# Four staging buffers, other entry waits of two attention stages, and two projection units in the last memory slots

## The chip, the cores and the metric

The kernel runs on one NeuronCore of a Trainium2 chip. TensorE (PE in the profile), VectorE (DVE), ScalarE (ACT), GpSimd (POOL) and SyncE (SP) each work through an instruction stream of their own, in order, and wait for one another on semaphores. The metric is the device time of one execution in microseconds (us); less is better.

## The reference

One layer of a decoder trunk with three parallel attention branches, run on a prompt of 512 tokens and on 8 sample tokens that share the weights:

```python
def branch_inputs(x, g_norm, w_in):
    h = rms_norm(x, g_norm) @ w_in
    qa, ka, va, za, qkv_b, zb, qm, zm, gates = jnp.split(h, IN_SPLIT_POINTS, axis=-1)
...
def merge_branches(x, o_a, o_b, o_m, za, zb, zm, gates, w_proj_a, w_proj_b, w_proj_m, w_out):
    p_a = (o_a.reshape(b, t, A_WIDTH) * jax.nn.silu(za)) @ w_proj_a
    p_b = (o_b.reshape(b, t, B_WIDTH) * jax.nn.silu(zb)) @ w_proj_b
    p_m = (o_m.reshape(b, t, M_WIDTH) * jax.nn.silu(zm)) @ w_proj_m
    g = jax.nn.sigmoid(gates).reshape(b, t, N_BRANCH, D_MODEL)
    mixed = g[:, :, 0] * p_a + g[:, :, 1] * p_b + g[:, :, 2] * p_m
    return x + mixed @ w_out
```

`o_a` is a differential attention with 4 heads, `o_b` a sliding-window attention in three dilated groups, `o_m` an attention into 256 memory tokens. For the prompt the keys and values come from `h`; the samples attend to caches as well, whose rows are gathered from HBM. The outputs are the two normalised results and the new keys and values of every branch, in rows by token.

## The kernel before

The input projection dominates. Its weights come in chunks of 256 columns. A chunk is loaded into `w_raw` (three buffers, SP's queue), ACT rounds it into `w_hi` (`hi_split`), DVE takes the rest into `w_lo` (`lo_split`), and PE multiplies high by high, low by high and high by low parts. A chunk is four **units** of PE work: a unit is 24 matmuls of 260 columns (8 slices of K, three products each) into one PSUM bank `pj`, which ACT then evacuates (`evacuate_unit`).

`SEQ` writes the order of the chunks out by hand, in six parts. Between the parts stand two attention stages. `attention("A")` has 16 softmax units; `attention("BM")` has 16 units of the windowed branch and 8 of the memory branch. Each stage is a loop over **slots** on every engine. In slot s PE computes `scores(s)`, `values(s - 3)` and `transposes(s - 2)` (one slot later for stage A); DVE does the maximum (`biased_max`), then `normalise(s - 1)`, and multiplies outputs by their gate (`gate_output`); ACT does `exps(s)` and `copy_probs(s - 2)`, which brings the transposed probabilities from PSUM to SBUF for `values`. So the memory part of stage BM is slots 16 to 23, and slots 24 to 26 only finish. The table `SLOTS` says in which slots PE also runs one projection unit (three chunks lie inside each stage). `VISITS` puts one sample's `sample_values` into slots 3, 6, ... 24: PE multiplies that sample's probabilities by cached values which POOL has loaded (`load_values`), and accumulates in `pj[1]`. While stage BM runs, units use `pj[0]` alone.

The results that must be stored by token are transposed in **staging jobs** beside the units (table `BESIDE`): PE transposes into one of two halves of `ps[0]` (`nat_job`), ACT copies to the SBUF buffer `stage` (`stage_job`), SP stores it to HBM (`store_rows`) and POOL copies the values into `v_b` (`copy_job`). Before, `stage` has two buffers, so job J waits until the store of job J - 2 has landed. The last chunk before stage BM carries five jobs, the last of them (8 rows) behind the chunk's last unit.

`narrow` is a separate buffer that holds cached values of even samples (`load_values`); nothing else uses it before.

The order in which PE enters a stage is set by waits in its own stream: before stage A it waits until the last projection unit is evacuated, before stage BM for that and for the last staging job. In slot 1 of stage BM it computes the samples' transposed probabilities (`samples_probs_b`), for which DVE must have made `g_b` (`samples_norm`), and the first `transposes` of the stage waits until DVE has copied them (`s_sev`).

Of the kernel before, what the change touches and what calls it, by code (L numbers as in the profile page):

```python
# [27 lines left out]
NS = 8  # L28
# [37 lines left out]
def build_kernel(nc, ins, outs):  # L66
    f32, f32r, i32 = mybir.dt.float32, mybir.dt.float32r, mybir.dt.int32
    ACT = mybir.ActivationFunctionType
# [43 lines left out]
    with ctx:  # L112
# [187 lines left out]
        s_pc = sem("nat_copied")  # L300
        s_out = [sem(f"stage_stored{i}") for i in range(2)]
        s_S = sem("scores")
# [83 lines left out]
        U0 = [0]  # L386
# [59 lines left out]
        PC = [0]  # L446
        OUTC = [0, 0]
        OUT_AT = []
        for J, (_, _, _, stores, copies) in enumerate(JOBS):
            PC.append(PC[-1] + len(copies))  # L450
            OUTC[J % 2] += 16 * len(stores)
            OUT_AT.append(OUTC[J % 2])

# [20 lines left out]
        for J, (n, *_) in enumerate(JOBS):  # L474
            BESIDE.setdefault((n + 1, 2 + seen[n] if n == 1 else 4 * seen[n] // 5), []).append(("job", J))
            seen[n] += 1
# [31 lines left out]

        SLOTS = {"A": [0, 1, 2, 4, 6, 8, 10, 12, 14, 16, 17, 18], "BM": [1, 3, 5, 7, 9, 11, 13, 15, 17, 20, 22, 24]}
        LAST_SLOT = {"A": OA_UNITS + 3, "BM": OB_UNITS + OM_UNITS + 2}  # L510
# [35 lines left out]
        def _(sp):  # L546
# [31 lines left out]
            def store_rows(n):  # L578

                for J in (i for what, i in beside(n) if what == "job"):  # L580
                    _, rows, _, stores, _ = JOBS[J]
                    for dst, a, b in stores:
                        wait_staged(sp, J)
                        sp.dma_start(dst, stage[0:rows, J % 2, a:b]).then_inc(s_out[J % 2], 16)

# [14 lines left out]
        def _(pool):  # L600
# [12 lines left out]
            def copy_job(J):  # L613
                _, rows, _, _, copies = JOBS[J]
                if not copies:
                    return
                wait_staged(pool, J)
                for dst, a, b in copies:
                    pool.tensor_copy(dst, stage[0:rows, J % 2, a:b]).then_inc(s_pc, 1)

            def load_ring(k):
# [5 lines left out]
                for J in range({"A": J_QA, "M": J_QM, "B": J_QM}[kind] - 1, {"A": J_QA, "M": J_QM, "B": J_QB}[kind]):  # L627
                    pool.wait_ge(s_out[J % 2], OUT_AT[J])
                if kind == "A":
# [60 lines left out]
            pool.wait_ge(s_nat, NJ)  # L690
            pool.memset(own_b, 0.0).then_inc(s_ownb, 1)
            for b in range(NS):
                load_values(b)
# [44 lines left out]
        def _(pe):  # L738
# [136 lines left out]
            def transposes(u):  # L875
                br, p, q = attn_slot(u)
                pe.wait_ge(s_cb, u + 1)
                pe.wait_ge(s_te, u)
                if u == OA_UNITS:
                    pe.wait_ge(s_sev, 3)  # L880
                for k in range(q + 1 if br == "A" else 4):
                    to = (1, 0, 2, 3)[k] if br == "B" else k
                    last = pe.transpose(pt_bank[:, 128 * to:128 * to + 128], sc[br][u % len(sc[br])][:, 128 * k:128 * k + 128], ident[:, :])  # L883
                last.then_inc(s_T, 1)

            def values_pair(u):
# [5 lines left out]
                if pair == 0:  # L892
                    pe.wait_ge(s_pc, PC[NJ])
                else:
                    pe.wait_ge(s_ob, pair)
# [42 lines left out]
            def attention(which):  # L938
                a, b = RANGES[which]
                late = TURNED[which]  # L940
                for s in range(a, b + late + 1):
                    if s < b:
                        scores(s)
                    if which == "BM" and s == a + 1:
                        samples_probs_b()
                    unit_first = which == "A" and s - a in FILL[which]
                    visit = VISITS.get(s - a) if which == "BM" else None
                    sample_first = visit is not None and s - 3 >= a + OB_UNITS
                    if unit_first:
                        project_unit(*FILL[which][s - a])  # L950
                    if sample_first:
                        sample_values(visit)
                    if a <= s - late - 1:
                        values(s - late - 1)
                    if visit is not None and not sample_first:
                        sample_values(visit)
                    if s - a in FILL[which] and not unit_first:
                        project_unit(*FILL[which][s - a])
                    if a <= s - late < b:
                        transposes(s - late)  # L960
# [48 lines left out]
            def sample_values(b):  # L1009
# [3 lines left out]
                if b == 0:  # L1013
                    pe.wait_ge(s_sev, 3)
                first, end = b == 0, b == NS - 1
# [12 lines left out]
            def samples_outputs():  # L1028

                pe.wait_ge(s_sov, 2)  # L1030
                pe.wait_ge(s_pv, NU)
                pe.wait_ge(s_fold, 4)
# [41 lines left out]
            pe.wait_ge(s_pc, PC[J_A])  # L1074
            pe.wait_ge(s_ev, U0[N_A])
            attention("A")
# [14 lines left out]
            wait_staged(pe, NJ - 1)  # L1091
            pe.wait_ge(s_ev, U0[N_BM])
            pe.wait_ge(s_km, NK)
# [79 lines left out]
        def _(act):  # L1173
# [95 lines left out]
            def stage_job(J):  # L1269
                _, rows, srcs, _, _ = JOBS[J]  # L1270
                act.wait_ge(s_nat, J + 1)
                w = 128 * len(srcs)
                if J >= 2:
                    act.wait_ge(s_out[J % 2], OUT_AT[J - 2])
                    act.wait_ge(s_pc, PC[J - 1])
                act.activation(stage[0:rows, J % 2, 0:w], bank[J % 2][0:rows, 0:w], ACT.Copy).then_inc(s_stage, 1)  # L1276

# [240 lines left out]
        def _(dve):  # L1518
# [182 lines left out]
            def attention(which):  # L1701
                a, b = RANGES[which]
                for s in range(a, b + TURNED[which] + 1):
                    if a <= s - 3 and (which == "A" or s >= a + OB_UNITS + 3):
                        gate_output(s - 3)
                    if s < b:
                        biased_max(s)
                    if a <= s - 3 and which == "BM" and s < a + OB_UNITS + 3:
                        gate_output(s - 3)
                    if a <= s - 1 < b:  # L1710
                        normalise(s - 1)
                    if which == "A" and s == 2:
                        low_a(qaT, qah, qal, 1, 4)
                    if which == "BM" and s == a + 1:
                        dve.wait_ge(s_saT, 2)
                        dve.tensor_copy(aT[:, 192:288], po_bank[:, 288:384]).then_inc(s_sev, 1)
                        dve.wait_ge(s_ownb, 1)
                        own_columns(swork, 0, 0, po_bank[:, 256:288])
                        own_columns(swork, 0, 1, po_bank[:, 384:416], 80).then_inc(s_sev, 1)
                    for n, half in SPLIT_LO[which].get(s - a, ()):  # L1720
# [133 lines left out]

            dve.wait_ge(s_spv, NS)
            dve.tensor_copy(ov_sa, pj[1][0:64, :]).then_inc(s_sov, 1)
            dve.tensor_copy(ov_sb, pj[1][64:128, :]).then_inc(s_sov, 1)
            link(dve.tensor_tensor(t_a, vn_a, aT[:, 64:96], ALU.mult))
# [156 lines left out]
```

## Time and profile before

| what | value |
|---|---|
| time before, median of 3 runs | 614.21 us (613.89 to 618.27) |
| the profiled execution's own time | 611.58 us |
| its span (first to last instruction) | 609.9 us |
| PE busy | 595.3 us, 98% of the span |
| DVE, ACT, POOL busy | 314.9, 280.1, 96.9 us |
| granted TensorE clock, mean | 0.999 of full speed |

PE is busy nearly all the time, and the chain that ended last lies on PE for 91% of the span. So what an edit can give back is time in which PE stands idle; the waits of the other engines matter where they end in one of PE's. In a timeline row the number in brackets is the idle time of the engine just before the row's first instruction, with what ended it. Starts are read from the profile; the ends of matmuls are modelled, so a difference of two starts is the safer number. The page prints the granted clock as 9 (0.9 or more of full speed) in all 40 slices.

### The profile page before, as it was taken

The page shows a single profiled execution, that of the slowest core. Times are in us where ns is not written, and L with a number is a line of the kernel's source. Part 1 is how long each engine was busy: PE and PEld are TensorE (multiplying, and loading weights), DVE is VectorE, ACT ScalarE, POOL GpSimd, SP SyncE. Part 2 cuts the span into 40 slices and gives each one's busy share as a digit, 9 for nine tenths or more (in the row PEclk, how much of TensorE's full clock was granted, in tenths as well). Part 3 has the DMA queues.
Part 4 walks back from the last instruction along what each step waited for, and adds up shares of the span by engine and source line. Part 5 has one row for each costly group of instructions (what it writes and reads, how often), then busy time and mean ns, then how long its engine had stood idle before and what let it go on. Part 6 is the DMA issues. An engine that isn't in the chain of part 4 may idle for free.

```text
span 609.9 us, 12144 instructions
## 1 busy us (share of the span) xinstructions
PE 595.3 (98%) x4963; PEld 552.7 (91%) x4963; DVE 314.9 (52%) x654; ACT 280.1 (46%) x573; POOL 96.9 (16%) x182
## 2 busy tenths in 40 slices
PE   8999999999999999999989999999999999999996
PEld 6999999888989999999978877789999999998774
DVE  4953113787415874675536547467644444345232
ACT  6964344577456423434454545474622422322142
POOL 2010100000013224556552332000000000010000
PEclk9999999999999999999999999999999999999999
DMA  8545533220236855777554524023532432251012
GB/s 296 162 129 191 176 128 104 70 70 2 70 123 193 264 191 177 235 221 247 159 164 147 201 89 155 26 71 104 149 129 70 149 128 70 81 208 27 1 37 103
DMA packets 58442, 81.02 MB, mean 133 GB/s; under 512 B 4602, under 2 KB 48178, under 8 KB 58131
## 3 DMA queue, kind: packets, MB, share of 16 engines
q1 hardware_dynamic: 49538, 54.54, 27.7%
q0 software_dynamic: 8848, 25.71, 13.4%
q8 instruction: 39, 0.64, 0.4%
q14 instruction: 17, 0.13, 0.1%
HBM read 72.99 MB, written 7.24 MB: 132 GB/s over the span
## 4 chain that ended last, share of the span: by engine, by line
PE 91%; DVE 3%; ACT 3%; DMA 2%; issue 1%; SPq 0%; ACTq 0%
PE pj L773 21%; PE pj L774 20%; PE pj L775 20%; PE pt_bank L883 3%; PE ps L784 2%; PE ps L773 2%; PE po_bank L926 2%; PE ps L774 2%; PE ps L775 2%; PE ps L865 2%; PE po_bank L909 1%; PE ps L1148 1%; PE ps L1150 1%; PE ps L1149 1%; PE pj L1148 1%; PE pj L1149 1%
## 5 line engine op out<-in xcount | busy, mean ns | idle before, releaser
L773 PE MATMUL pj<-xh,w_hi 128*128 128x260 f32 x1024 | 294.2, 287 | 0.1
L774 PE MATMUL pj<-xh,w_lo 128*128 128x260 f32 x1024 | 289.2, 282 | 0.0
L775 PE MATMUL pj<-xl,w_hi 128*128 128x260 f32 x1024 | 289.0, 282 | 0.0
L773 PEld LDWEIGHTS pj<-xh,w_hi 128*128 128x128 f32 x1024 | 192.8, 188 | 5.4 <-issue 3.8
L774 PEld LDWEIGHTS pj<-xh,w_lo 128*128 128x128 f32 x1024 | 192.8, 188 | 0.2
L775 PEld LDWEIGHTS pj<-xl,w_hi 128*128 128x128 f32 x1024 | 192.9, 188 | 0.0
L1532 DVE TENSOR_TENSOR w_lo<-w_raw,w_hi 128x1024 fp32r<-128x1024 f32 x76 | 90.4, 1221 | 138.7 <-ACT w_hi L1183 138.7
L1183 ACT ACTIVATE w_hi<-w_raw 128x1024 fp32r<-128x1024 f32 x76 | 76.9, 1049 | 0.0
L1254 ACT ACTIVATE gate<-pj 128x260 f32<-128x260 f32 x44 | 17.0, 386 | 66.7 <-PE pj L775 66.6
L1311 ACT ACTIVATE work<-pt_bank 128x512 f32<-128x512 f32 (+3 forms) x40 | 21.2, 530 | 19.3 <-PE pt_bank L883 18.5
L1254 ACT ACTIVATE region<-pj 128x260 f32<-128x260 f32 x28 | 10.8, 385 | 41.6 <-PE pj L775 41.6
L773 PE MATMUL ps<-oh,w_hi 128*128 128x260 f32 x96 | 27.3, 285 | 0.7 <-DVE ol L1891 0.3
L774 PE MATMUL ps<-oh,w_lo 128*128 128x260 f32 x96 | 27.2, 283 | 0.0
L775 PE MATMUL ps<-ol,w_hi 128*128 128x260 f32 x96 | 27.1, 282 | 0.0
L1486 ACT ACTIVATE mixh<-mix_t 128x260 fp32r<-128x260 f32 x16 | 6.8, 422 | 39.6 <-DVE mix_t L1922 39.6
L630 POOL DMA_DIRECT2D q_all<-q_rows x8 | 4.4, 555 | 127.5 <-DMA q_rows<-stage 108.3
L1254 ACT ACTIVATE vT<-pj 128x260 f32<-128x260 f32 (+1 forms) x22 | 8.4, 383 | 34.6 <-PE pj L775 34.6
L1276 ACT ACTIVATE stage<-ps 128x512 f32<-128x512 f32 (+3 forms) x32 | 16.8, 543 | 13.7 <-DMA out<-stage 13.5
L702 POOL DMA_DIRECT2D y_nat<-in_x_prompt x4 | 2.1, 529 | 124.4 <-ACT gate L1254 124.4
L1504 ACT ACTIVATE gate<-y_nat 128x512 f32<-128x512 f32 (+1 forms) x10 | 6.3, 632 | 29.5 <-DVE y_nat L1960 27.8
L883 PE MATMUL pt_bank<-ident_sb,work 128*128 128x128 f32 x120 | 19.8, 279 | 0.0
L773 PEld LDWEIGHTS ps<-oh,w_hi 128*128 128x128 f32 x96 | 18.1, 188 | 1.3 <-DVE ol L1891 0.5
(355 smaller groups left out, 957.0 us busy)
## 6 DMA issues: line engine op xcount, KB each, us to landing
w_raw<-in_w_in SPq DMA_DIRECT2D x64, 512.0 KB, 4.3
ring<-in_cache_diff_kv POOLq DMA_DIRECT2D x24, 256.0 KB, 3.5
out<-stage SPq DMA_DIRECT2D x19, 256.0 KB
w_raw<-in_w_out SPq DMA_DIRECT2D x8, 512.0 KB, 4.8
ring<-in_cache_mem_kv POOLq DMA_DIRECT2D x12, 256.0 KB, 3.7
w_raw<-in_w_mem_kv SPq DMA_DIRECT2D x4, 512.0 KB, 7.5
region<-in_x_prompt SPq DMA_DIRECT2D x4, 512.0 KB, 9.8
q_all<-q_rows POOLq DMA_DIRECT2D x8, 256.0 KB, 3.7
```

The costliest lines, as they stand in the source:

```text
L773: pe.matmul(out, wh, mh, start=(i == 0), stop=False)
L774: pe.matmul(out, wl, mh, start=False, stop=False)
L775: last = pe.matmul(out, wh, ml, start=False, stop=(i == n - 1))
L784: last = pe.transpose(bank[J % 2][0:rows, 128 * c:128 * c + 128], src, ident[:, :])
L865: last = pe.matmul(S[:, 512 * c:512 * c + 128 * (q + 1)], qx[rows, p, 128 * q:128 * q + 128], kx[rows, p, 0:128 * (q + 1)], start=(i == 0) ...
L883: last = pe.transpose(pt_bank[:, 128 * to:128 * to + 128], sc[br][u % len(sc[br])][:, 128 * k:128 * k + 128], ident[:, :])
L926: last = pe.matmul(out, v_a[:, k, 128 * p:128 * p + 128], P[:, 128 * k:128 * k + 128], start=(k == 0), stop=(k == q))
L1183: act.activation(high_half(n, s), w_raw[:, m % 3, :, :], ACT.Copy).then_inc(s_hi, 1)
L1254: act.activation(evac_dest(key, tile, a, b), pj_of(u)[:, 0:b - a], func).then_inc(s_ev, 1)
L1276: act.activation(stage[0:rows, J % 2, 0:w], bank[J % 2][0:rows, 0:w], ACT.Copy).then_inc(s_stage, 1)
L1311: act.activation(P[:, 0:w], pt_bank[:, 0:w], ACT.Copy).then_inc(s_te, 1)
L1532: dve.tensor_tensor(low_half(n, s), w_raw[:, m % 3, :, :], high_half(n, s).bitcast(f32), ALU.subtract).then_inc(s_lo, 1)
```

## The change

Four things are edited.

1. Staging goes round over four buffers instead of two: `stage` for J % 4 = 0, 1 and `narrow` for 2, 3 (`staged`), with four store semaphores. Job J waits for the store of job J - 4. Before POOL loads the first sample's values into `narrow`, it now waits for all copies and for the last stores from `narrow`. The five jobs of the last chunk stand behind units 0, 0, 1, 1, 2 of it instead of 0, 0, 1, 2, 3.
2. PE enters stage A without waiting for the last evacuation, and stage BM with the evacuations of all chunks but the last. `samples_probs_b` stands in slot 2 instead of slot 1, behind the scores; DVE's copies of it also go to slot 2, ahead of `normalise`; the wait for the last of these copies moves from the first `transposes` to the first `values_pair`, and the first `sample_values` needs only two of the three.
3. DVE's copies of the samples' accumulated values (`ov_sa`, `ov_sb`) go from behind the stage into slot 25, one behind the last visit.
4. The units of slots 22 and 24 go to slots 25 and 26, where they stand ahead of `values`.

```diff
-            OUTC[J % 2] += 16 * len(stores)
-            OUT_AT.append(OUTC[J % 2])
+            OUTC[J % 4] += 16 * len(stores)
+            OUT_AT.append(OUTC[J % 4])
+
+        def staged(J, rows, a, b):
+
+            return (stage, narrow)[J % 4 // 2][0:rows, J % 2, a:b]
...
-            BESIDE.setdefault((n + 1, 2 + seen[n] if n == 1 else 4 * seen[n] // 5), []).append(("job", J))
+            BESIDE.setdefault((n + 1, 2 + seen[n] if n == 1 else seen[n] // 2 if n == N_BM - 2 else 4 * seen[n] // 5), []).append(("job", J))
...
-        SLOTS = {"A": [0, 1, 2, 4, 6, 8, 10, 12, 14, 16, 17, 18], "BM": [1, 3, 5, 7, 9, 11, 13, 15, 17, 20, 22, 24]}
+        SLOTS = {"A": [0, 1, 2, 4, 6, 8, 10, 12, 14, 16, 17, 18], "BM": [1, 3, 5, 7, 9, 11, 13, 15, 17, 20, 25, 26]}
...
             pool.wait_ge(s_nat, NJ)
             pool.memset(own_b, 0.0).then_inc(s_ownb, 1)
+            pool.wait_ge(s_pc, PC[NJ])
+            for i in range(2, 4):
+                pool.wait_ge(s_out[i], OUTC[i])
             for b in range(NS):
                 load_values(b)
...
-                if u == OA_UNITS:
-                    pe.wait_ge(s_sev, 3)
...
                 if pair == 0:
                     pe.wait_ge(s_pc, PC[NJ])
+                    pe.wait_ge(s_sev, 3)
...
-                    if which == "BM" and s == a + 1:
+                    if which == "BM" and s == a + 2:
                         samples_probs_b()
-                    unit_first = which == "A" and s - a in FILL[which]
+                    unit_first = s - a in FILL[which] and (which == "A" or s - a > OB_UNITS + OM_UNITS)
...
                 if b == 0:
-                    pe.wait_ge(s_sev, 3)
+                    pe.wait_ge(s_sev, 2)
...
                 pe.wait_ge(s_sov, 2)
-                pe.wait_ge(s_pv, NU)
+                pe.wait_ge(s_ob, OB_UNITS // 2 + OM_UNITS)
...
             pe.wait_ge(s_pc, PC[J_A])
-            pe.wait_ge(s_ev, U0[N_A])
             attention("A")
...
-            pe.wait_ge(s_ev, U0[N_BM])
+            pe.wait_ge(s_ev, U0[N_BM - 1])
             pe.wait_ge(s_km, NK)
             attention("BM")
...
-                if J >= 2:
-                    act.wait_ge(s_out[J % 2], OUT_AT[J - 2])
-                    act.wait_ge(s_pc, PC[J - 1])
-                act.activation(stage[0:rows, J % 2, 0:w], bank[J % 2][0:rows, 0:w], ACT.Copy).then_inc(s_stage, 1)
+                if J >= 4:
+                    act.wait_ge(s_out[J % 4], OUT_AT[J - 4])
+                    act.wait_ge(s_pc, PC[J - 3])
+                act.activation(staged(J, rows, 0, w), bank[J % 2][0:rows, 0:w], ACT.Copy).then_inc(s_stage, 1)
...
+                    if which == "BM" and s - a == max(VISITS) + 1:
+                        dve.wait_ge(s_spv, NS)
+                        dve.tensor_copy(ov_sa, pj[1][0:64, :]).then_inc(s_sov, 1)
+                        dve.tensor_copy(ov_sb, pj[1][64:128, :]).then_inc(s_sov, 1)
...
+                    if which == "BM" and s == a + 2:
+                        dve.wait_ge(s_saT, 2)
+                        dve.wait_ge(s_ownb, 1)
+                        own_columns(swork, 0, 0, po_bank[:, 256:288])
+                        own_columns(swork, 0, 1, po_bank[:, 384:416], 80).then_inc(s_sev, 1)
+                        dve.tensor_copy(aT[:, 192:288], po_bank[:, 288:384]).then_inc(s_sev, 1)
...
-                    if which == "BM" and s == a + 1:
-                        dve.wait_ge(s_saT, 2)
-                        dve.tensor_copy(aT[:, 192:288], po_bank[:, 288:384]).then_inc(s_sev, 1)
-                        dve.wait_ge(s_ownb, 1)
-                        own_columns(swork, 0, 0, po_bank[:, 256:288])
-                        own_columns(swork, 0, 1, po_bank[:, 384:416], 80).then_inc(s_sev, 1)
...
-            dve.wait_ge(s_spv, NS)
-            dve.tensor_copy(ov_sa, pj[1][0:64, :]).then_inc(s_sov, 1)
-            dve.tensor_copy(ov_sb, pj[1][64:128, :]).then_inc(s_sov, 1)
```

PE at the entry of stage BM, before: the last staging job (8x128 into `ps`), the scores of the first two units (`ps<-region`), then the samples' probabilities (`po_bank<-vT`), and only then the unit of slot 1.

```order
L784 MATMUL ps<-ident_sb,region 8x128 [waits nat_staged,proj_evacuated]
L784 MATMUL ps<-ident_sb,region 8x128
L784 MATMUL ps<-ident_sb,vT 8x128 x2
L835 MATMUL ps<-region 128x128 [waits k_multiplied,biased_max,proj_evacuated,nat_staged]
L835 MATMUL ps<-region 128x128 x3
L841 MATMUL ps<-region 32x256 x8
L1003 MATMUL po_bank<-vT 128x32 [waits samples_norm]
```

The same place of the changed kernel, from the last unit of the chunk on (its lines are moved by 5 to 7):

```order
L780 MATMUL pj<-xh,w_hi 128x260
L781 MATMUL pj<-xh,w_lo 128x260
L782 MATMUL pj<-xl,w_hi 128x260
L842 MATMUL ps<-region 128x128 [waits k_multiplied,biased_max,proj_evacuated,nat_staged]
L842 MATMUL ps<-region 128x128 x3
L848 MATMUL ps<-region 32x256 x8
L780 MATMUL pj<-xh,w_hi 128x260 [waits proj_evacuated,half_lo]
```

The staging job has gone ahead of the chunk's last unit, and the unit of slot 1 follows the scores directly; the samples' probabilities come a slot later.

PE at the end of stage BM, before: the last two `transposes` (`pt_bank`) and `values` (`po_bank<-work,vm`) follow each other with nothing between, and then comes the first unit of the next part (`pj`).

```order
L883 MATMUL pt_bank<-ident_sb,work 128x128 [waits probsT_copied,probs]
L883 MATMUL pt_bank<-ident_sb,work 128x128 x3
L934 MATMUL po_bank<-work,vm 64x128 [waits o_bm_gated,probsT_copied]
L934 MATMUL po_bank<-work,vm 64x128 x3
L883 MATMUL pt_bank<-ident_sb,work 128x128 [waits probsT_copied,probs]
L883 MATMUL pt_bank<-ident_sb,work 128x128 x3
L934 MATMUL po_bank<-work,vm 64x128 [waits o_bm_gated,probsT_copied]
L934 MATMUL po_bank<-work,vm 64x128 x3
L773 MATMUL pj<-xh,w_hi 128x260 [waits half_lo,proj_evacuated,exps,biased_max]
```

The same end of the changed kernel, from the last `transposes` on:

```order
L888 MATMUL pt_bank<-ident_sb,work 128x128 [waits probsT_copied,probs]
L888 MATMUL pt_bank<-ident_sb,work 128x128 x3
L780 MATMUL pj<-xh,w_hi 128x260 [waits proj_evacuated]
...
L782 MATMUL pj<-xl,w_hi 128x260
L940 MATMUL po_bank<-work,vm 64x128 [waits o_bm_gated,probsT_copied]
L940 MATMUL po_bank<-work,vm 64x128 x3
L780 MATMUL pj<-xh,w_hi 128x260 [waits half_lo,proj_evacuated,exps,biased_max]
```

A unit of 24 matmuls now stands between each of the last two `transposes` and its `values`; slots 22 and 24 have none any more, so that slots 21 to 24 follow each other without a unit.

POOL ahead of the first sample's values, before and after:

```order
L689 DMA vT<-in_c_bias_sb 32x211 [waits new_values_kept,nat_done]
L619 COPY v_b<-stage 128x256 [waits nat_staged] x4
L691 MEMSET vT 128x512 [waits nat_done]
L656 TENSOR_LOAD pages
L656 ISA x2
```

```order
L623 COPY v_b<-narrow 128x256 [waits nat_staged]
L623 COPY v_b<-stage 128x256 [waits nat_staged] x2
L623 COPY v_b<-narrow 128x256 [waits nat_staged]
L695 MEMSET vT 128x512 [waits nat_done]
L660 TENSOR_LOAD pages [waits stage_stored3,stage_stored2,nat_copied]
L660 ISA x2
```

Nothing has moved here, but the reading of the page number, which opens `load_values(0)`, now waits for the last two stores from `narrow`.

## Rows read from the trace of the kernel before

**Rows 1.** The page: busy times, and PE's waits (us in total, times, longest).

```profile
PE 595.3 (98%) x4963; PEld 552.7 (91%) x4963; DVE 314.9 (52%) x654; ACT 280.1 (46%) x573; POOL 96.9 (16%) x182
...
PE po_bank L934 <- ACT work L1311: 1.4, 2, 0.7
...
PE po_bank L926 <- ACT work L1311: 0.7, 1, 0.7
```

**Rows 2.** Timeline of PE, entry of stage A (start us, us, instruction).

```profile
107.21 0.33 PE L865 MATMUL ps<-kah,qah 64*128 64x128 f32 x2 [0.68 <-ACT region L1254]
...
114.41 0.44 PE L865 MATMUL ps<-kah,qah 64*128 64x384 f32 x2
```

**Rows 3.** Timeline of DVE, entry of stage A.

```profile
111.45 0.29 DVE L1649 CUSTOM_DVE_ANT_0 work<-ps,region 128x128 f32<-128x128 f32 x1
...
119.23 0.69 DVE L1649 CUSTOM_DVE_ANT_0 prod<-ps,region 128x512 f32<-128x512 f32 x1 [0.56 <-PE ps L865]
```

**Rows 4.** Timeline of PE, last unit of the chunk and entry of stage BM.

```profile
306.00 0.39 PE L773 MATMUL pj<-xh,w_hi 128*128 128x260 f32 x1
...
308.99 0.38 PE L784 MATMUL ps<-ident_sb,region 128*8 128x128 f32 x2
...
310.26 0.72 PE L835 MATMUL ps<-region 64*128 64x128 f32 x8 [0.68 <-ACT stage L1276]
...
312.59 0.40 PE L1003 MATMUL po_bank<-vT 32*128 32x32 f32 x2 [0.98 <-DVE vT L1743]
...
318.68 0.62 PE L1018 MATMUL pj<-g_fin,region 128*32 128x512 f32 x2
```

**Rows 5.** Timeline of ACT, same place.

```profile
306.39 0.60 ACT L1276 ACTIVATE stage<-ps 128x512 f32<-128x512 f32 x1 [4.16 <-DMA out<-stage]
...
309.63 0.59 ACT L1276 ACTIVATE stage<-ps 8x512 f32<-8x512 f32 x1
310.23 1.28 ACT L1344 ACT_TABLE_LOAD   x1
```

**Rows 6.** Timeline of DVE, same place: the second unit's maximum.

```profile
313.30 0.69 DVE L1657 CUSTOM_DVE_ANT_0 work<-ps,bias_b 128x512 f32<-128x512 f32 x1
```

**Rows 7.** Timeline of SP: stores from the staging buffers, by issue.

```profile
174.03 0.30 SPq L584 DMA_DIRECT2D q_rows<-stage  x1
188.77 0.29 SPq L584 DMA_DIRECT2D q_rows<-stage  x1
...
300.81 9.73 SPq L584 DMA_DIRECT2D out<-stage  x5
```

**Rows 8.** Timeline of POOL: loads that waited for two stores; first and last load for sample 0.

```profile
177.43 0.55 POOL L630 DMA_DIRECT2D q_all<-q_rows  x1 [108.34 <-DMA q_rows<-stage]
190.77 0.54 POOL L632 DMA_DIRECT2D q_all<-q_rows  x1 [10.23 <-DMA q_rows<-stage]
...
310.87 0.55 POOL L658 DMA_DIRECT2D g_fin<-in_cache_diff_kv  x1 [0.69 <-issue]
...
314.56 0.51 POOL L662 DMA_DIRECT2D narrow<-in_cache_win_kv  x1
```

**Rows 9.** Line 662 alone, window 310 to 315.2 us: landing of sample 0's last load.

```profile
DMA to landing us min/median/max: 2.6/2.6/2.6
```

**Rows 10.** Timeline of PE, memory slots of stage BM and its end.

```profile
374.71 0.70 PE L871 MATMUL ps<-kmT,region 64*128 64x256 f32 x4
375.47 0.66 PE L934 MATMUL po_bank<-work,vm 128*64 128x128 f32 x8
...
395.65 0.60 PE L883 MATMUL pt_bank<-ident_sb,work 128*128 128x128 f32 x4
396.94 0.66 PE L934 MATMUL po_bank<-work,vm 128*64 128x128 f32 x8 [0.69 <-ACT work L1311]
...
398.88 0.66 PE L934 MATMUL po_bank<-work,vm 128*64 128x128 f32 x8 [0.69 <-ACT work L1311]
399.46 0.39 PE L773 MATMUL pj<-xh,w_hi 128*128 128x260 f32 x1
```

More of the change, by code:

```diff
@@ L300, in build_kernel @@
         s_pc = sem("nat_copied")
-        s_out = [sem(f"stage_stored{i}") for i in range(2)]
+        s_out = [sem(f"stage_stored{i}") for i in range(4)]
         s_S = sem("scores")
@@ L446, in build_kernel @@
         PC = [0]
-        OUTC = [0, 0]
+        OUTC = [0] * 4
         OUT_AT = []
@@ L583, in store_rows @@
                         wait_staged(sp, J)
-                        sp.dma_start(dst, stage[0:rows, J % 2, a:b]).then_inc(s_out[J % 2], 16)
+                        sp.dma_start(dst, staged(J, rows, a, b)).then_inc(s_out[J % 4], 16)
             for m in range(4, 2 * len(SEQ)):
@@ L618, in copy_job @@
                 for dst, a, b in copies:
-                    pool.tensor_copy(dst, stage[0:rows, J % 2, a:b]).then_inc(s_pc, 1)
+                    pool.tensor_copy(dst, staged(J, rows, a, b)).then_inc(s_pc, 1)
             def load_ring(k):
@@ L627, in load_ring @@
                 for J in range({"A": J_QA, "M": J_QM, "B": J_QM}[kind] - 1, {"A": J_QA, "M": J_QM, "B": J_QB}[kind]):
-                    pool.wait_ge(s_out[J % 2], OUT_AT[J])
+                    pool.wait_ge(s_out[J % 4], OUT_AT[J])
                 if kind == "A":
```

## The prediction

> **What bounds the kernel now.** I read the page first: PE is busy 595.3 of a span of 609.9 us [rows 1], and the chain that ended last lies on it. So the change can only be worth what it takes from PE's 14.6 us of idle time, or adds to it. The list of PE's waits names where a part of that lies; the long waits of the other engines in their lists (DVE for ACT's rounding, ACT for a matmul, SP for a free weight buffer) are slack. Then I read PE's timeline at the three places that the change touches. At the entry of stage A the first scores come at 107.21 after 0.68 us of idleness that an evacuation ended [rows 2]. At the entry of stage BM there are 0.68 us until the last staging copy is done and then 0.98 us until `g_b` is there [rows 4]. At the end of stage BM PE stands 0.69 us twice between `transposes` and `values`, waiting for `copy_probs` [rows 10]; these are the two cases of the 1.4 us in the list [rows 1]. Together that is 0.68 + 0.68 + 0.98 + 0.69 + 0.69 = 3.72 us. A hole measured from start to start is some 0.1 us longer than the idle time shown, since the modelled end of a matmul lies behind the point at which the next could have begun: 0.4 us more over four holes, as the upper end. What the change does not touch is the rest, such as the 0.7 us at L926 [rows 1].
>
> **The entry of stage A** loses its wait for the last evacuation. The scores need the rounded queries and keys, which are made before, and write `ps[0]`, which that evacuation does not read. So 0.68 us go. What could bring them back is DVE: its first maximum starts at 111.45 [rows 3], set by the weight split ahead of it and not by the scores, so it does not move. Who needs it is `scores(2)` at 114.41 [rows 2], then at 113.7: over 1.7 us of cover remain after a maximum of twice 0.29. The fourth maximum at 119.23 is itself idle for 0.56 us until PE's scores are there [rows 3], so from there on DVE moves with PE. I take 0.7.
>
> **Four staging buffers** by themselves I cost at nothing. ACT stood 4.16 us until a store had landed, and others like it, but the only PE wait that staging ends is the 0.68 us at 310.26 [rows 4, 5]. Their worth is that job J - 4 landed long ago, so that the last job can go ahead of the chunk's last unit. The unit started at 306.00 and took 2.99 us to 308.99, where the job's transposes stood for about 0.46 [rows 4]. With these ahead, the unit ends at 306.00 + 0.46 + 2.99 = 309.45 and the scores start there, not at 310.26: 0.8 us. The copy on ACT (0.59, begun 0.64 after the transposes [rows 4, 5]) then lies under that unit.
>
> **The samples' probabilities** no longer stand ahead of slot 1's unit, so the 0.98 us of waiting for `g_b` are covered by 2.99 us of matmuls. What is late next is the maximum of the second unit, which `scores(2)` needs for a free `ps`. Before, it ran at 313.30 for 0.69 [rows 6], to 313.99; it follows ACT's table load at 310.23, which no longer has a staging copy of 0.59 in front of it but a unit that ends 0.46 later [rows 5], so it comes 0.1 to 0.2 earlier. PE arrives at 309.45 + 1.35 (310.26 to the start of the wait at 311.61) + 2.99 = 313.79. That is a new wait of 0 to 0.2; I take 0.1. DVE's copies of the probabilities now stand ahead of `normalise` of the second unit, which is needed only after the next unit: nothing, and 0.3 us at most if that cover went.
>
> **The first sample's values** are the new gate. POOL now waits, ahead of their loads, for the last two stores from `narrow`. Queued behind that wait are all eight samples' loads, and PE waits for the first of them at the first visit. PE reaches it at 309.45 + 1.35 + 0.1 + (318.68 - 312.59 = 6.09 for the same work in another order) = 317.0, where it was at 318.68 [rows 4]. The job's transposes move to about 305.4 (ahead of the last unit and some small matmuls), its copy ends 1.23 later at 306.65, the store is issued at 306.7. How long such a store takes no row shows at that place. The nearest rows are stores of 8 rows that POOL waited for: issued at 174.03 and 188.77, with POOL going on at 177.43 and 190.77 [rows 7, 8], so 3.4 and 2.0 us. A store of 256 KB, issued at 300.81, let ACT go on at 306.39 [rows 5, 7]: 5.6 us, which I keep as the far end. With 2.0 to 3.4 POOL goes on at 308.7 to 310.1. From there it is 0.69 to the first load, 3.69 to the last (310.87 to 314.56) and 2.6 until that has landed [rows 8, 9], 6.98 in all: 315.7 to 317.1, against 317.0. I take 0.1 us of waiting, since the small stores are the like ones; the job of 256 KB before it, issued at about 303.6, would be there at 309.2 by 5.6 us and sets nothing.
>
> The Trainium skill, page "DMA: Bandwidth & Descriptors", section "Anatomy of one DMA — SWDGE (gpsimd) path", gives about 2.0 us plus the bytes at 436 GB/s, fitted to DMAs that GpSimd issues. By that the 16 KB store would take an estimated 2.04 us, the visit would not wait at all, and the sum below would be 0.1 better; it agrees with the 2.0 us of one row and not with the 3.4 us of the other.
>
> **The end of stage BM.** Units in slots 25 and 26 stand where PE waited for `copy_probs`: 2.99 us of matmuls over waits of 0.69, so 1.38 us go. The price is in slots 22 to 24, which lose their units. One bare slot can be seen before: scores at 374.71, `values` at 375.47, modelled end of the scores 375.41 [rows 10]. That is 0.06 us, and 0.13 against scores that a unit follows. With two more such slots, and `normalise` close behind in slot 22, I take 0.2; the bound is 0.69 for each of three slots, 2.1, if the copy were to lie open there as at the end. The two units share one bank, and the first unit of the next part follows in it after only 0.59 us of `values` (398.88 to 399.46 [rows 10]); ACT needs about that to evacuate: 0.1. The splits of the next weights and DVE's copies of the samples' sums, 25th slot instead of behind the stage, lie beside units; no PE wait named them.
>
> **The sum.** 0.7 + (0.8 + 1.0) + 1.4 = 3.9 goes, 0.1 + 0.1 + 0.2 + 0.1 = 0.5 comes, and I keep 0.1 for small things: 3.3 us. The profiled execution took 611.58 us; by this it would take 608.3, with a span of 606.6. The median of the three runs is 2.63 us above that execution, so the forecast is 614.21 - 3.3 = 610.9 us, 0.5% less. About 1% is what a measurement of this kernel can tell from no change, so the likely verdict is "the same". The likeliest case by itself spans gains of 2.5 to 4.0 us: 610.2 to 611.7.
>
> **Rivals.** *The first visit waits for a store* (0.10). If the 8-row store lands as late as the large one, 5.6 us, POOL goes on at 312.3, the values are there at 319.3, and PE waits 2.3 us: a gain of 1.0, 613.2 us. For it: by the estimates above four large stores are issued in the 6 us ahead of it. Against it: the small stores of [rows 7, 8]. The Trainium skill, same page, section "Issuing engines are not separate DMA queues", says that DMAs of all issuing engines run on the same 16 DMA engines and interleave; that speaks for this rival, and no row here parts the small store from the large ones.
>
> *The holes come back a step later* (0.16). Either bare slots cost 0.69 each, 2.1 in place of 0.2, a gain of 1.4; or the entry of stage A is held by another wait, a gain of 2.6: 611.6 to 612.8 us. For it: at the end of the stage the same step lies open with 0.69 [rows 10]. Against it: the bare slot that can be seen, where the scores stand between `transposes` and `values`.
>
> *Slower* (0.03). The store gate alone decides: the visit waits 306.7 + L + 6.98 - 317.0 us for a landing time L, and 3.4 us of that eat the rest of the gain when L is 6.7. At L = 8 the wait is 4.7 and the kernel is 1.3 us slower, 615.5. The longest landing shown is 5.6.
>
> *The holes are larger than shown* (0.06): the 0.4 us of ramps and no new wait, a gain of 4.1 to 4.6, 609.6 to 610.1 us. A change that moves nothing is excluded: the waits are no longer in PE's stream.
>
> **Chances and range.** The forecast's case has 0.65. From 609.5 to 613.3 the range holds it, the larger holes, the returning holes and most of the waiting visit. Faster by over 1% would need 6.1 us, more than all these holes: 0.02. Slower by over 1% has no mechanism here but an unforeseen one: 0.02. Within 1%: 0.96.
>
> **What would show it.** In the changed profile PE's list has no wait for ACT's region, stage or `copy_probs` of L940 near 0.7, and none near 1.0 for `g_b`. The first scores of stage BM start within 0.2 us of the last unit. If the visit waits, its row has an idle time that a DMA ended. If the bare slots cost, idle times of 0.2 to 0.7 stand before `values` in slots 22 to 24. Wrong would be: PE's busy time up by as much as its idle time fell, or a new wait of over 1 us at the first visit.

## The result, and the profile after

| | before | after |
|---|---|---|
| time, median of 4 | 614.94 us (613.89 to 618.27) | 607.59 us (607.08 to 608.83) |
| the profiled execution | 611.58 us, span 609.9 | 608.83 us, span 607.2 |
| ratio of the times | | 0.989 [0.987, 0.9911] |

A fourth execution of the kernel before has moved its median from 614.21 to 614.94 us. The medians differ by 7.35 us, the two profiled executions by 2.75. The forecast was 610.9 us with a range of 609.5 to 613.3: the kernel is faster than its lower end, and what came is the case "faster by over 1%", which had 0.02.

PE's busy time and its list of waits after the change (page and list; us in total, times, longest), beside [rows 1]:

```profile
PE 595.8 (98%) x4963; PEld 554.0 (91%) x4963; DVE 314.9 (52%) x654; ACT 281.0 (46%) x573; POOL 97.0 (16%) x182
...
PE ps L754 <- DVE region L1556: 1.2, 1, 1.2
PE pt_bank L754 <- DVE region L1556: 1.0, 1, 1.0
PE po_bank L932 <- ACT work L1316: 0.7, 1, 0.7
```

All five waits of the sum are out of the list; L932 is the old L926, which the change does not touch. The two waits at L754 are at the start, for the first input tiles. PE's timeline after, at the places of [rows 2, 4, 10]:

```profile
107.85 0.33 PE L872 MATMUL ps<-kah,qah 64*128 64x128 f32 x2
...
309.91 0.28 PE L782 MATMUL pj<-xl,w_hi 128*128 128x260 f32 x1
310.12 0.72 PE L842 MATMUL ps<-region 64*128 64x128 f32 x8
...
314.46 0.71 PE L842 MATMUL ps<-region 64*128 64x128 f32 x8
...
317.46 0.62 PE L1024 MATMUL pj<-g_fin,region 128*32 128x512 f32 x2
...
383.11 0.70 PE L878 MATMUL ps<-kmT,region 64*128 64x256 f32 x4
383.87 0.66 PE L940 MATMUL po_bank<-work,vm 128*64 128x128 f32 x8
...
396.12 0.66 PE L940 MATMUL po_bank<-work,vm 128*64 128x128 f32 x8
396.76 0.36 PE L780 MATMUL pj<-xh,w_hi 128*128 128x260 f32 x1
```

No row has an idle time in brackets: the scores follow the unit within 0.21 us, the first visit at 317.46 waits for nothing, and the bare slot goes from scores to values in 0.76 us, as in [rows 10]. To compare executions I take the stretch from the last input's transposes to the end of the span, which leaves the start out. Those transposes, of the kernel before and of the kernel after:

```profile
33.58 0.66 PE L747 MATMUL ps<-ident_sb,region 8*128 8x8 f32 x8
```

```profile
34.94 0.66 PE L754 MATMUL ps<-ident_sb,region 8*128 8x8 f32 x8
```

Before, the **stretch behind the start** is 609.9 - 33.58 = 576.3 us, after 607.2 - 34.94 = 572.3: 4.06 us less, by the unrounded rows below. It comes in four steps, each a difference of starts measured from that row: 0.72 at the first scores of A (107.21 against 107.85), 0.78 more at the first scores of BM (310.26, 310.12), 1.08 more at the first visit (318.68, 317.46), 1.48 more at the first unit behind the stage (399.46, 396.76). The start itself took 1.36 us longer in the profiled execution after. So one pair of profiles accounts for 4.06 us behind the start, and the medians for 6 to 7. The experiments look for the other 2 to 3.

### The profile page after: what moved, and what is told of

It reads as the page before. It is cut to its first block, busy times and chain, and to the rows that moved or that the text cites. A ratio compares the mean times of both kernels' runs of the same rounds, so it can differ in the third digit from the quotient of the medians.

```text
span 607.2 us, 12143 instructions
## 1 busy us (share of the span) xinstructions
PE 595.8 (98%) x4963; PEld 554.0 (91%) x4963; DVE 314.9 (52%) x654; ACT 281.0 (46%) x573; POOL 97.0 (16%) x182
## 4 chain that ended last, share of the span: by engine, by line
PE 94%; ACT 2%; DVE 1%; DMA 1%; issue 1%; SPq 0%; ACTq 0%
PE pj L780 21%; PE pj L781 21%; PE pj L782 21%; PE pt_bank L888 3%; PE ps L791 2%; PE ps L780 2%; PE po_bank L932 2%; PE ps L781 2%; PE ps L782 2%; PE ps L872 2%; PE po_bank L915 1%; PE ps L1153 1%; PE ps L1155 1%; PE ps L1154 1%; PE pj L1155 1%; PE pj L1154 1%
## 5 line engine op out<-in xcount | busy, mean ns | idle before, releaser
L1253 ACT ACTIVATE region<-pj 128x260 f32<-128x260 f32 (+1 forms) x16 | 6.2, 387 | 27.2 <-PE pj L782 27.1
```

## The experiments

**The same two kernels again, and the change in two parts.** Two theories stood: START (the rest lies in the first 35 us) and STORES (the stores of the staging buffers land late in most executions, and the profile of before happened to miss it). In the experiments a diff shows the lines that tell an edit apart; `...` stands for further lines of the change that belong to it.

Edit: none, the kernel before. 

> The kernel before, unchanged. Theory START: the changed kernel's stages are worth 4.06 us (the time from the last input transposes, 33.58 and 34.94 us into the two profiled executions, to the end, 576.3 and 572.3 us), and the rest of the 7.35 us between the medians lies in the first 35 us, which differ from execution to execution because TensorE's granted clock falls there in some. Then this profile shows the last input transposes at 33.5 to 38 us, 576.3 +- 0.3 us from there to the end, and the time is 611.5 to 616 us, ratio 1.000 +- 0.003. Theory STORES: in most executions the stores from the two staging buffers land later than in the profiled one and TensorE waits for ACT's staging; then the part behind the start is 578 to 580 us and TensorE's waits for staging sum to 2 us or more.

Measured: 612.89 us, ratio 0.9988 [0.9977, 0.9999], which also says how far such a comparison can be off. Its profile took 611.0 us, the stretch behind the start is 609.3 - 32.94 = 576.4, as START expected.

Edit: the whole change. 

> The changed kernel, unchanged, beside the kernel before on one chip. START: ratio 0.9934 +- 0.002 (4.06 of 614), since both draw their starts from the same spread; 572.3 +- 0.3 us behind the start. STORES: ratio 0.987 to 0.990, as in the first comparison, 572.3 us behind the start.

Measured: 607.56 us, ratio 0.9903 [0.9886, 0.992]; stretch 606.3 - 33.91 = 572.4.

Edit 1 alone:

```diff
...
-                if J >= 2:
-                    act.wait_ge(s_out[J % 2], OUT_AT[J - 2])
...
+                if J >= 4:
+                    act.wait_ge(s_out[J % 4], OUT_AT[J - 4])
...
```

> Edit 1 alone: four staging buffers, the five last jobs behind units 0, 0, 1, 1, 2, POOL's wait for the stores from narrow; entry waits and slots as before. START: the 0.68 us at the entry of stage BM shrink to the wait for the last evacuation, about 0.3 us, the 0.98 us for the samples' probabilities grow by the same or stay: gain 0 to 0.5 us, ratio 0.9992 to 1.000. STORES: gain of 3 us or more, ratio 0.995 or less.

Measured: 613.38 us, ratio 0.9991 [0.9978, 1.0004]. STORES falls: without the waits for stores nothing is gained.

Edits 3 and 4 alone:

```diff
-... 15, 17, 20, 22, 24]}
+... 15, 17, 20, 25, 26]}
...
```

> Edits 3 and 4 alone: units in slots 25 and 26 instead of 22 and 24, DVE's copies of the samples' sums in slot 25; staging and entries as before. Both theories: the two waits of 0.69 us go; from the last units to the first unit of the next part the changed kernel was 1.48 us shorter, so a gain of 1.3 to 1.5 us, ratio 0.9976 to 0.9979.

Measured: 611.72 us, ratio 0.9972 [0.996, 0.9984], 1.7 us, as the 1.48 of the trace. START is in doubt: the kernel after was to come out at 0.9934, give or take 0.002, and 0.9903 lies below that, though its interval reaches into it; its stretch behind the start is 4 us shorter again, the gain 6 us again. The further profiles of before, below, decide against START: they show the missing time behind the start.

**A new theory, from the profile of edit 1 alone.** Its stretch is 612.5 - 33.00 = 579.5 us, 3 us longer than that of before, though it does the same work. PE's two waits at the entry of BM there, and the windows at that place (us; busy us of PE, PEld, DVE, ACT, POOL with counts; PEclk; DMA share; GB/s):

```profile
309.62 0.71 PE L842 MATMUL ps<-region 64*128 64x128 f32 x8 [0.52 <-issue]
...
312.17 0.63 PE L1010 MATMUL po_bank<-vT 32*128 32x32 f32 x2 [1.21 <-DVE vT L1750]
```

```profile
310.00:312.00 2.00, 0.96 (x23) 0.38 (x19) 0.54 (x3) 1.99 (x4) 1.38 (x3) 1.00 0.34 127
312.00:314.00 2.00, 1.83 (x9) 1.84 (x10) 1.43 (x7) 2.00 (x5) 1.84 (x5) 0.52 0.82 258
314.00:316.00 2.00, 2.00 (x11) 1.94 (x11) 1.03 (x5) 0.70 (x2) 1.40 (x3) 0.50 0.60 213
316.00:318.00 2.00, 2.00 (x11) 2.00 (x11) 0.00 (x0) 0.00 (x0) 1.86 (x4) 0.50 0.84 272
318.00:320.00 2.00, 2.00 (x17) 1.79 (x16) 0.00 (x0) 0.39 (x1) 0.00 (x0) 0.78 0.39 129
```

The same 2 us in the first profile of before:

```profile
314.00:316.00 2.00, 2.00 (x18) 2.00 (x18) 1.20 (x7) 1.39 (x4) 1.62 (x4) 1.00 0.81 264
```

Right behind two waits of 0.52 and 1.21 us the granted clock falls to half, and PE starts 11 matmuls in 2 us where it started 18 in the first profile of before. Neither profile of before shows such a fall, but both were among the shortest of its executions. Over the comparisons of this study that list a clock for it, the kernel before ran 85 times:

```
mean granted clock   executions   time
0.999 to 1.000            9       610.87 to 612.27 us, median 611.49
0.988 to 0.996           76       612.26 to 616.29 us, median 614.07
```

So the theory CLOCK AT THE ENTRY: in most executions of before the clock falls behind the waits of [rows 4], and the removal of these waits gives back what the fall costs as well. Its rival, WAITS ALONE, says that only the waits' own length can be gained. The test leaves every wait in place and gives PE something to do in it:

```diff
...
+            pe.wait_ge(s_sev, 1)
+            keep_busy(3)
             wait_staged(pe, NJ - 1)
...
                     if which == "BM" and s == a + 1:
+                        keep_busy(4)
                         samples_probs_b()
```

Here `keep_busy(n)` is n matmuls of `ones` into `pt_bank`, whose results nothing reads. 

> The kernel before with every wait kept, and seven matmuls of the constant ones (128x128, 0.24 us each by the start's rows) onto a bank that nothing reads at that time, ahead of the two waits at the entry of BM: 3 ahead of the wait of 0.68 us, 4 ahead of that of 0.98 us. They compute nothing that is used. CLOCK AT THE ENTRY (the granted clock falls to its lower level behind these two waits in most executions of the kernel before, and that costs about 3 us; the look at the four buffers alone caught it at 0.50 to 0.52 from 312 to 318 us): TensorE does not stand still there, the clock stays at 1.00 in 300 to 320 us, most executions show 0.998 to 1.0, and the time falls by 2 to 3 us although no wait is gone: ratio 0.995 to 0.997. WAITS ALONE (what the kernel gains is the length of the waits that go, and the clock is the chip's own affair): 0.9995 to 1.001, and clocks of 0.991 to 0.994 as before.

Measured: 612.13 us, ratio 0.9956 [0.994, 0.9971], 2.7 us less (1.8 to 3.7 by the interval) although PE has more to do and every wait is still in the program. The windows of this run, with the same columns:

```profile
308.00:312.00 4.00, 3.99 (x49) 3.36 (x48) 0.00 (x0) 2.75 (x5) 1.76 (x4) 1.00 0.38 135
312.00:316.00 4.00, 4.00 (x40) 3.69 (x32) 2.59 (x11) 3.99 (x9) 3.00 (x7) 1.00 0.59 191
316.00:320.00 4.00, 4.00 (x51) 2.90 (x51) 1.46 (x9) 0.59 (x3) 3.26 (x6) 1.00 0.76 229
```

PE is busy through the entry and the clock is 1.00; the stretch is 610.5 - 34.16 = 576.3, just that of the two short profiles of before. WAITS ALONE is out. One part of the expectation did not come: only two of the six executions have a mean clock of 0.998 or more, the others 0.994 to 0.997. The profiled one has 0.994, and its clock falls at the start instead (0.65 from 12 to 16 us), which this edit does not touch.

**Which wait it takes.** The entry of BM in the new order, without the four buffers:

```diff
...
-                    if which == "BM" and s == a + 1:
+                    if which == "BM" and s == a + 2:
                         samples_probs_b()
...
```

> Edit 2's part at the entry of BM alone, without the four buffers: the wait of 0.98 us for the samples' probabilities goes, the one of 0.68 us for the last staging copy stays. WAITS ALONE: 0.8 us, ratio 0.9987. CLOCK AT THE ENTRY: 0.9987 if the one wait that stays is enough to bring the clock down, 0.995 if it takes both.

Measured: 610.77 us, ratio 0.9945 [0.9926, 0.9963], 3.4 us for a wait of 0.98. The other wait is still in its profile, and the clock is 1.00 behind it:

```profile
310.07 0.72 PE L835 MATMUL ps<-region 64*128 64x128 f32 x8 [0.67 <-ACT stage L1275]
```

```profile
312.00:316.00 4.00, 4.00 (x48) 3.36 (x46) 2.71 (x11) 3.47 (x7) 3.38 (x6) 1.00 0.69 240
```

In the execution that was profiled the one wait did not bring it down.

The same with edit 1's buffers (the diffs of edit 1 and of this entry together). 

> The four buffers and the entry of BM together, nothing at the entry of A nor in the last memory slots: both waits at the entry of BM go, 0.7 and 0.8 to 1.1 us. WAITS ALONE: 1.5 to 1.8 us, ratio 0.997 to 0.9975. CLOCK AT THE ENTRY: these and the fall of the clock, 2.4 us more in most executions: 4 us, ratio 0.993 to 0.994, clocks of 0.996 to 1.0.

Measured: 611.12 us, ratio 0.9939 [0.9923, 0.9956]; the stretch is 609.7 - 35.21 = 574.5, 1.85 less than 576.3, which is the 0.78 + 1.08 of the profile after. No wait is left at the entry, and the clock is 1.00 there. The mean clocks are 0.991 to 0.996 instead of the 0.996 to 1.0 expected; the profiled execution has its fall at the start (0.77 and 0.81 from 12 to 20 us), the lower ones have no profile. The time is no lower than the 610.77 of the entry alone, although one more wait is gone; the intervals overlap.

The kernel after with the old entry of BM put back, its wait for the chunk's last evacuation with it:

```diff
...
-                    if which == "BM" and s == a + 2:
+                    if which == "BM" and s == a + 1:
                         samples_probs_b()
...
```

> The kernel after with the order of before at the entry of BM: a wait of 1.2 to 1.7 us is back there. WAITS ALONE: 1.2 to 1.7 us slower than the kernel after, ratio 0.992 to 0.993. CLOCK AT THE ENTRY: the clock falls again in most executions and 4 us are lost, ratio 0.996 to 0.997, clocks of 0.991 to 0.994, and the lower level in 312 to 320 us where the profile catches it.

Measured: 610.79 us, ratio 0.9938 [0.9923, 0.9953], between the two, so it was run again beside the kernel after. 

> The kernel after once more, on the chip and beside the runs on which the three others are measured. Both theories: ratio 0.989 to 0.991, clocks of 0.995 to 1.0, none below 0.995, since nothing stands still at the entry of BM.

> The kernel after with the order of before at the entry of BM once more, now beside the kernel after on one chip: the first time it lay at 0.9938, between what the two theories said. WAITS ALONE: slower than the kernel after by the wait that is back, 1.2 to 1.7 us (0.0020 to 0.0028 of the time). CLOCK AT THE ENTRY: by that and the fall of the clock, 3 to 4 us (0.0049 to 0.0065); the profile caught 0.61 from 312 to 316 us and the stretch behind the start took 575.6 us, 3.3 more than with the kernel after.

Measured: after 607.83 us (0.9887 [0.9863, 0.9911]), the other 610.89 us (0.9948 [0.9929, 0.9968]): 3.06 us slower, of which the waits are about 1.6. The first profile had the fall (0.61 from 312 to 316 us, stretch 575.6), the second did not (1.00, stretch 573.8, 1.6 more than after's 572.2). So the fall comes in some of its executions, and cost 1.5 to 1.7 us in the one that shows it (its waits are 0.52 and 1.19 us, against 0.52 and 0.96 in the other).

**The fall in the kernel before itself,** more profiles of it (no edit). 

> The kernel before, one look. Its two profiles so far lay among the shortest of its executions and show a granted clock of 1.00 through both attention stages. CLOCK AT THE ENTRY: a profile whose mean clock is 0.991 to 0.994, as most of its executions, shows the lower level in some microseconds behind 312 us and nowhere else behind the start, and its stretch from the last input's transposes to the end is 2 to 3 us longer than 576.4. WAITS ALONE: the lower level is spread elsewhere.

> As the look before it: the kernel before, for a profile in which its mean clock is below 0.996. CLOCK AT THE ENTRY: the lower level behind 312 us; WAITS ALONE: elsewhere.

> As the two looks before it, CLOCK AT THE ENTRY: the lower level behind 312 us where the mean clock is below 0.996; WAITS ALONE: elsewhere.

Measured: 614.9, 614.08 and 614.95 us; all three have it. The first one's list of waits, windows and PE timeline:

```profile
PE po_bank L1003 <- DVE vT L1743: 1.0, 1, 1.0
PE ps L835 <- ACT stage L1276: 0.9, 1, 0.9
```

```profile
308.00:312.00 4.00, 3.02 (x39) 2.09 (x37) 0.00 (x0) 2.86 (x5) 1.60 (x4) 1.00 0.38 135
312.00:316.00 4.00, 3.11 (x16) 3.05 (x17) 2.92 (x13) 3.69 (x8) 3.51 (x6) 0.66 0.77 237
316.00:320.00 4.00, 4.00 (x20) 3.92 (x19) 0.09 (x1) 0.00 (x0) 2.83 (x5) 0.50 0.76 247
320.00:324.00 4.00, 4.00 (x50) 2.57 (x49) 2.35 (x6) 1.69 (x4) 0.00 (x0) 0.98 0.06 20
```

```profile
310.57 0.71 PE L835 MATMUL ps<-region 64*128 64x128 f32 x8 [0.88 <-ACT stage L1276]
...
312.89 0.40 PE L1003 MATMUL po_bank<-vT 32*128 32x32 f32 x2 [0.98 <-DVE vT L1743]
...
314.65 0.59 PE L773 MATMUL pj<-xh,w_hi 128*128 128x260 f32 x1
...
318.72 0.42 PE L773 MATMUL pj<-xh,w_hi 128*128 128x260 f32 x1
318.93 0.42 PE L774 MATMUL pj<-xh,w_lo 128*128 128x260 f32 x1
...
320.15 0.71 PE L835 MATMUL ps<-region 64*128 64x128 f32 x8
```

The waits are those of [rows 4] to 0.2 us. Behind them the matmuls of the unit come 0.21 us apart (318.72, 318.93), at the lower of the clock's two levels, 1.2 GHz, instead of 0.12. The unit takes 320.15 - 314.65 = 5.50 us, against 3.09 in the first profile of before (313.73 to 316.82), and the probabilities ahead of it 1.76 instead of 1.14: 3.0 us together. The two starts of before:

```profile
313.73 0.39 PE L773 MATMUL pj<-xh,w_hi 128*128 128x260 f32 x1
...
316.82 0.72 PE L835 MATMUL ps<-region 64*128 64x128 f32 x8
```

The stretch is 613.2 - 33.72 = 579.5, 3.2 longer than 576.3; in the third profile 579.5 too. In the second it is 578.0; there the clock fell at the start as well (0.85 and 0.72 from 12 to 20 us), and the fall behind the entry is shorter. The first profile of all of before has PEclk 1.00 in the same windows, with the same waits: in this kernel the fall is a matter of the execution, and two profiles that missed it looked like the rule. That the missing time lies behind the start in all three also settles START.

**The entry of A alone:**

```diff
             pe.wait_ge(s_pc, PC[J_A])
-            pe.wait_ge(s_ev, U0[N_A])
             attention("A")
```

> The entry of A alone: the wait of 0.68 us for the last evacuation ahead of the first scores of A goes. Both theories: 0.7 us, ratio 0.9988, if the clock never falls behind that wait; the profiles so far show 1.00 from 100 to 120 us in every run. A ratio below 0.997 would mean that it falls there too.

Measured: 612.86 us, ratio 0.9981 [0.9964, 0.9998], about 1.2 us, with the 0.7 inside; no profile shows a clock below 1.00 behind that entry.

**Two new versions, for the start.** In the profiles of the kernel after the clock falls between 12 and 20 us as well.

```diff
-            warm_up(6)
+            warm_up(3)
```

> A new version: the kernel after with three matmuls of ones ahead of the first projection in place of six. In both profiles of the kernel after the granted clock fell between 12 and 20 us, the six took 2.8 us there instead of 1.6, and the first projection began at 15.62 us though its last operand was there at 14.64. If the six are on the path: 0.7 to 1.0 us faster than the kernel after in the executions in which the clock falls there, ratio 0.988 to 0.9895. If the clock then falls in the projections instead: no gain, 0.990.

Measured: 608.5 us, ratio 0.9905 [0.9882, 0.9928]: no gain; the clock fell all the same (0.78 and 0.79 in 12 to 20 us).

```diff
-            warm_up(9)
+            warm_up(12)
             transpose_input(1)
             spread_gain()
-            warm_up(6)
+            warm_up(4)
```

> The kernel after with the matmuls of ones moved: twelve ahead of the second input tile's transposes in place of nine (TensorE waits 0.3 to 1.3 us there), four ahead of the first projection in place of six. If standing still there is what brings the clock down in 12 to 20 us: clocks of 0.998 to 1.0, and 0.7 to 1.2 us faster than the kernel after. If not: 0.990, as before, and the clocks of 0.995 to 0.997 stay.

Measured: 607.13 us (606.97 to 608.03), ratio 0.9879 [0.9855, 0.9902]. The windows of the kernel after, in the run beside it, and of this one:

```profile
12.00:16.00 4.00, 4.00 (x17) 2.75 (x17) 3.73 (x9) 3.97 (x10) 0.00 (x0) 0.77 1.02 364
16.00:20.00 4.00, 4.00 (x30) 4.00 (x30) 3.93 (x8) 3.49 (x9) 0.00 (x0) 0.81 0.83 273
```

```profile
12.00:16.00 4.00, 3.61 (x19) 2.19 (x18) 3.78 (x9) 3.97 (x10) 0.00 (x0) 1.00 1.05 377
16.00:20.00 4.00, 4.00 (x36) 3.90 (x35) 3.93 (x8) 3.85 (x10) 0.00 (x0) 1.00 0.81 264
```

The clock stays at 1.00 in this profile, and the five executions have clocks of 0.997 to 0.999 against 0.995 to 0.998. The time is 0.7 us below that of the kernel after, with intervals that overlap: the best time here, but not told apart from the kernel after.

## Why the prediction was wrong, step by step

- **Entry of A**, taken as 0.7: 0.72. Right.
- **Entry of BM**, taken as 0.8 + 1.0 less 0.1 and 0.1: 0.78 + 1.08 = 1.86 against 1.6. The two deductions were not needed: the second scores at 314.46 show no wait, and neither does the visit. The gate that was feared was open: POOL's loads for the first sample start at 310.17 to 313.67, the last of them landed 2.7 us later in this trace, at 316.4, 1.1 ahead of the visit at 317.46.
- **Four buffers**, costed at nothing by themselves: 0.9991. Right, and so is their use: the wait of 0.68 us in [rows 4] is still there (0.67) in the run of the new entry without them, and gone with them.
- **End of stage BM**, 1.4 less 0.2 and 0.1: 1.48 against 1.1. The bare slots cost 0.06 us each, as one slot of [rows 10] showed, and the shared bank 0.06 (396.12 to 396.76, against 0.58 in [rows 10]); with these prices added back each of the two holes was worth 0.83, 0.14 more than its idle time, the "upper end" of the prediction.
- **The sum**, 3.3 us: behind the start 4.06, that is the rival "the holes are larger than shown" (0.06), and its sizes are mended by that. By itself it would have moved the forecast by 0.8 us.
- **The step that failed** is the last one: "The median of the three runs is 2.63 us above that execution, so the forecast is 614.21 - 3.3". It saw that the profiled execution lay 2.63 us below the median and carried those 2.63 over unexplained, as if they belonged to every kernel. In the main they belonged to the waits that the change removes: the fall of the granted clock behind the entry of BM, 1.7 to 3.2 us in the profiles of before that have it. No profile of the kernel after has that fall. Nine of the 85 executions of before show no fall by their mean clock. Which of the other 76 have it behind the entry can only be estimated: the seven profiles of any kernel with a fall at the start alone have means of 0.994 to 0.996, the six with 0.991 to 0.993 all have one behind the entry (one more, with 0.995, has its only fall there); by that measure it is at least the 60 executions at 0.992 or less. So 4.06 of waits and 2.6 to 2.7 of clock (614.07 less 611.49 between before's executions at a lower and at the full mean clock, and the 2.7 of the filled waits) make 6.7 at most. From this goes what the kernel after itself pays for a fall at the start, which all three of its profiles have and which the version with the moved matmuls puts at about 0.7, an estimate: 6.0 to 6.7, and its three ratios stand for 6.0 to 6.9 us. No rival had this: the prediction does not mention the clock, whose mean in its one profile was 0.999.

The Trainium skill has the mechanism, page "TensorE: Matmul & The Clock Gate", section "HAM oscillation — how this bites in real kernels": idle stretches throw TensorE back to half its clock, and the work behind them is paid at half speed. The pace of 0.21 us against 0.12 agrees with that. It warns of long idle gaps, and its case is a long wait for a transfer in every step of a loop; here two waits of about 1 us, once, came ahead of the fall, so on their length the traces differ from it, and the measurement decides. The next section, "A second HAM failure mode: psum-queue depth-cycling", where frequent short idleness between groups of matmuls does it, is nearer to that.

What stays open: why the clock holds in 9 of 85 executions of before (the two of them that have a profile show the same waits), and whether the first of the two waits alone would ever bring it down (in the runs of the entry of BM alone, clocks went down to 0.994, and only one of them has a trace). The start differs with its own fall: in the eight profiles of the study with a clock of 1.00 from 12 to 20 us the last input's transposes start at 32.94 to 33.73 us, in the ten with a fall there at 33.50 to 35.21. What brings the clock down there in some executions was not shown.

## What to carry to other kernels

When the profiled execution is shorter than the median by more than the runs scatter, what it lacks is a part of the kernel's time: look for it in further profiles before a sum is carried over to the median. A wait of TensorE ahead of dense work can cost its own length plus the slow stretch behind it, so its price is read from an execution in which the clock fell, and a few matmuls that nobody reads, put ahead of the wait, show in one run which part is which. Sums of idle times were 0.04 to 0.14 us short for each hole; differences of starts are the better number.

## What the runs showed that was not expected

- Behind two waits of 0.88 and 0.98 us, 2.3 us apart, the clock was at its lower level from about 313 to 320 us, and behind 0.68 and 0.98 in another execution it stayed at 1.00; single waits of 0.7 us at the entry of A and twice at the end of stage BM left it at 1.00 in every profile.
- Work that computes nothing made the kernel 2.7 us faster: seven matmuls inside waits that stayed in the program.
- The stretch behind the start repeats to 0.2 us while the clock holds: 572.2 to 572.4 in three profiles of after, 576.3 to 576.4 in two of before and in the run with filled waits. What scatters in these profiles is the clock, and the start.
